# Smaller first conditioning chunks, tokens in eight loads, own chunk normalized later, conditioning broadcast made on the chip

**Profiler page.** The page is one execution under the profiler, slowest core; times in us unless marked ns, Lnnn a source line. Parts: engine busy times, 40 slices in busy tenths (PEclk is TensorE's granted clock), DMA queues, the critical chain, the costliest instruction groups (busy, mean ns, idle before and its releaser), DMA issues.

```text
span 1060.8 us, 12841 instructions; the slowest of 8 cores (1042.3 to 1060.8 us)
## 1 busy us (share of the span) xinstructions
PE 898.0 (85%) x5196; PEld 534.5 (50%) x5196; DVE 416.5 (39%) x874; ACT 205.1 (19%) x341; POOL 94.0 (9%) x68
## 2 busy tenths in 40 slices
PE   0389999899989799889899999899977776767775
PEld 0157766667667677657799984433312211212111
DVE  4646544866875759667785201300000000000001
ACT  5523315113311121221334210101100000000000
POOL 0113222212121111221000000000000000000000
PEclk9889988899899899989999999889999999999998
DMA  9999999698788978887779999999999999999995
GB/s 285 334 312 318 334 325 287 203 293 288 246 289 275 301 270 282 299 297 251 285 260 291 302 329 323 341 327 327 338 324 343 324 344 329 329 338 329 339 330 191
DMA packets 89098, 321.82 MB, mean 303 GB/s; under 512 B 11728, under 2 KB 11856, under 8 KB 88272
## 3 DMA queue, kind: packets, MB, share of 16 engines
q1 hardware_dynamic: 74064, 266.48, 76.5%
q10 hardware_dynamic: 14976, 54.53, 15.5%
HBM read 320.45 MB, written 0.52 MB: 303 GB/s over the span
## 4 chain that ended last, share of the span: by engine, by line
PE 53%; DMA 39%; DVE 5%; issue 1%; ACT 1%; SPq 0%; ACTq 0%; DVEq 0%
DMA ring<-in_w_stream 27%; PE bank L1356 12%; DMA raw<-in_w_stream 6%; PE bank L1478 4%; PE bank L1479 4%; PE bank L1480 4%; DMA ada_w<-in_w_adat 3%; DMA ada_w<-in_w_ada 3%; PE bank L1293 3%; PE bank L1456 3%; PE bank L1529 2%; PE bank L1328 2%; PE bank L1382 2%; PE bank L1513 2%; PE bank L1530 2%; PE bank L1531 2%
## 5 line engine op out<-in xcount | busy, mean ns | idle before, releaser
L1356 PE MATMUL bank<-ring,hid 128*64 128x512 f32 x512 | 137.6, 627 | 53.0 <-DMA ring<-in_w_stream 52.4
L947 DVE SCALAR_TENSOR_TENSOR ada_w<-ada_w,c_row 128x1024 f32<-128x1024 f32 x112 | 145.4, 1309 | 60.8 <-DMA ada_w<-in_w_adat 60.5
L1356 PE MATMUL bank<-ring,xs 128*64 128x512 f32 x512 | 126.5, 626 | 20.4 <-DMA ring<-in_w_stream 17.1
L571 POOL TENSOR_TENSOR lo<-raw,hi 128x512 fp32r<-128x512 f32 x64 | 93.8, 1485 | 401.8 <-ACT hi L603 401.8
L1478 PE MATMUL bank<-hl,hi 128*128 128x512 f32 x320 | 118.4, 370 | 0.0
L1479 PE MATMUL bank<-hl,hi 128*128 128x512 f32 x320 | 111.4, 348 | 0.0
L1480 PE MATMUL bank<-hl,lo 128*128 128x512 f32 x320 | 110.9, 347 | 0.0
L1356 PEld LDWEIGHTS bank<-ring,hid 128*64 128x64 f32 x512 | 26.9, 137 | 158.1 <-DMA ring<-in_w_stream 152.3
L1356 PEld LDWEIGHTS bank<-ring,xs 128*64 128x64 f32 x512 | 33.3, 141 | 100.5 <-DMA ring<-in_w_stream 55.1
L1229 DVE SCALAR_TENSOR_TENSOR x<-bank,mod,x 128x64 f32<-128x64 f32 x16 | 3.4, 277 | 192.2 <-PE bank L1583 192.2
L603 ACT ACTIVATE hi<-raw 128x1024 fp32r<-128x1024 f32 x32 | 33.9, 1060 | 209.9 <-DMA raw<-in_w_gates 103.1
(11 more groups left out here) (189 smaller groups left out, 1163.8 us busy)
## 6 DMA issues: line engine op xcount, KB each, us to landing
ring<-in_w_stream SPq DMA_DIRECT2D x288, 512.0 KB, 19.0
ada_w<-in_w_adat SPq DMA_DIRECT2D x112, 512.0 KB, 6.3
raw<-in_w_stream ACTq DMA_DIRECT2D x86, 512.0 KB, 8.2
ada_w<-in_w_ada SPq DMA_DIRECT2D x64, 512.0 KB, 10.2
raw<-in_w_gates ACTq DMA_DIRECT2D x18, 512.0 KB, 6.0
raw<-in_w_gates SPq DMA_DIRECT2D x14, 512.0 KB, 13.3
x_all<-in_xt SPq DMA_DIRECT2D x4, 1536.0 KB, 16.5
early<-in_w_stream SPq DMA_DIRECT2D x6, 512.0 KB, 11.1
```

The lines of the kernel that those rows point to most:

```text
L571: pool.tensor_tensor(lo_of(u)[:, half], raw_of(u)[:, half], hi_of(u)[:, half].bitcast(F32), ALU.subtract).then_inc(lo_done, 1)
L947: dve.scalar_tensor_tensor(w, w, 1.0, c_row[:, half], ALU.mult, ALU.mult, accum_out=sums[:, n:n + 1]).then_inc(ada_summed, 1)
L1356: mm = pe.matmul(dst[half * OWN:(half + 1) * OWN, :], src[:, 2 * i + half, 0:OWN], raw_of(u)[:, half * HALF:(half + 1) * HALF], start=firs ...
```

**Old kernel.**

| | before |
|---|---|
| time, median of 3 (lowest to highest) | 1070.86 us (1068.86 to 1072.31) |
| profiled execution, slowest core's span | 1060.8 us (cores 1042.3 to 1060.8) |
| busy: PE, VectorE, ScalarE, GpSimd | 898.0, 416.5, 205.1, 94.0 us |
| moved by DMA | 321.82 MB, mean 303 GB/s |
| 50 to 60 us: PE busy, granted clock, DMA share | 3.81 us, 0.50, 0.97 |
| 100 to 150 us: PE busy, granted clock, DMA share | 49.28 us, 0.94, 0.99 |
| 150 to 200 us | 45.99 us, 0.91, 0.90 |
| 200 to 280 us: PE busy | 80.00 us |
| 700 to 1000 us: DMA share | 1.00 |

**Task.**

```python
# x (1, 512, 2048), ctx (1, 256, 2048), c (1, 2048), c_ctx (2048), all float32; one layer
sh1, sc1, g1, sh2, sc2, g2 = split(silu(c) @ w_ada + b_ada, 6)          # w_ada 2048 x 12288
csh1, csc1, ... = split(silu(c_ctx) @ w_ada + b_ada, 6)
h_lat = rms_norm(x, norm1_gain) * (1 + sc1) + sh1
h_ctx = rms_norm(ctx, norm1_gain) * (1 + csc1) + csh1
lat, cx = h_lat @ w_in, h_ctx @ w_in                                     # w_in 2048 x 7168
# group A: u, v -> gelu, v normed, mixed over 128 tokens, u * mixed
# group B: q, i, f_fwd, f_bwd, g -> two gated linear recurrences over all tokens, readout
x = x + g1 * (concat(A, B) @ w_out)
h = rms_norm(x, norm2_gain) * (1 + sc2) + sh2
x = x + g2 * (square(relu(h @ w_ff1)) @ w_ff2)
out = rms_norm(x, final_gain)
```

**Modification.** The conditioning chunks become 1, 1, 2, 2, 2, 2, 2, 2, 1, 1 k-tiles. The tokens come in eight loads of two k-tiles. The last two squares are no longer added by VectorE but summed by TensorE in the same accumulation. The `chunk` and the mask are loaded later, and the chunk's squares, sum, root and scaling are spread over k-tiles 6 to 15 of the gate stage. The reciprocals of the row norms are taken in two parts, of which the second stands behind the copy of the first conditioning sums. The broadcast row `c_row` is no longer loaded: VectorE multiplies the identity with the activated conditioning columns, four products with a matrix of ones spread it over the partitions, ScalarE copies the four banks.

```diff
-CHUNKS = (2,) * 8
+CHUNKS = (1, 1) + (2,) * 6 + (1, 1)
+CHUNK_OF = [j for j, n in enumerate(CHUNKS) for _ in range(n)]
+MADE_AT = {CHUNK_AT[j]: j + 1 for j in range(len(CHUNKS) - 1)}
+X_PIECES = 8
+SUMMED = KT - 2
+OWN_SQUARED, OWN_SUMMED, OWN_ROOT, OWN_SCALED = 6, 7, 9, 10
...
-    UNITS_AMONG_ADA1.setdefault(8 * (8 * _u // len(PAIR_BLOCKS) // 2) + 7, []).append(_u)
+    UNITS_AMONG_ADA1.setdefault(ADA1_AT[CHUNK_OF[8 * _u // len(PAIR_BLOCKS)] + 1] - 1, []).append(_u)
...  SyncE
-            for g in range(4):
-                sp.dma_start(x_all[:, 4 * g:4 * g + 4], xt[:, 4 * g:4 * g + 4]).then_inc(x_landed[g], 16)
-            sp.dma_start(chunk[:], chunk_t).then_inc(chunk_landed, 16)
-            sp.dma_start(mask_f32[:], meet_mask).then_inc(mask_landed, 16)
-            sp.dma_start(c_row[:].rearrange("p a b -> p (a b)"), c_row_in.partition_broadcast(P)).then_inc(c_row_landed, 16)
+            for g in range(X_PIECES):
+                part = slice(g * KT // X_PIECES, (g + 1) * KT // X_PIECES)
+                sp.dma_start(x_all[:, part], xt[:, part]).then_inc(x_landed[g], 16)
...
+                if n == ADA1_AT[3] - 1:
+                    sp.dma_start(mask_f32[:], meet_mask).then_inc(mask_landed, 16)
+                if n == ADA1_AT[OWN_SQUARED // 2] + 3:
+                    sp.dma_start(chunk[:], chunk_t).then_inc(chunk_landed, 16)
...  ScalarE
-            act.activation(sq_chunk[:], chunk[:], ACT.Square).then_inc(squared, 1)
-            act.wait_ge(c_row_landed, 16)
-            act.activation(c_row[:], c_row[:], ACT.Silu).then_inc(c_row_ready, 1)
             act.wait_ge(sums_done, 1)
-            act.activation(rstd_all[:, 0:HALF], bank[0][:], ACT.Sqrt, bias=EPS_COL, scale=1.0 / D)
-            act.activation(rstd_all[:, HALF:], bank[1][:, 0:TOK + P - HALF], ACT.Sqrt, bias=EPS_COL, scale=1.0 / D).then_inc(root, 1)
+            act.activation(rstd_all[:, 0:HALF], bank[0][:], ACT.Sqrt, bias=EPS_COL, scale=1.0 / D).then_inc(root, 1)
+            act.activation(rstd_all[:, HALF:TOK], bank[1][:, 0:TOK - HALF], ACT.Sqrt, bias=EPS_COL, scale=1.0 / D).then_inc(root, 1)
+            act.wait_ge(spread_done, 1)
+            for i, src in enumerate(SPREAD_BANKS):
+                act.activation(c_row[:, i // 2, i % 2 * HALF:(i % 2 + 1) * HALF], src[:], ACT.Copy).then_inc(c_row_ready, 1)
...
                 tokens_hi(kt)
+                if kt == OWN_SQUARED:
+                    act.wait_ge(chunk_landed, 16)
+                    act.activation(sq_chunk[:], chunk[:], ACT.Square).then_inc(own_squared, 1)
+                if kt == OWN_ROOT:
+                    act.wait_ge(own_sums, 1)
+                    act.activation(rstd_own, OWN_SUMS, ACT.Sqrt, bias=EPS_COL, scale=1.0 / D).then_inc(own_root, 1)
+                for k in own_scaled_at(kt):
+                    own_shifted(k)
...  VectorE
+            dve.wait_ge(cs_ready, 1)
+            dve.tensor_tensor(spread[:], IDENT.unsqueeze(1).to_broadcast([P, KT, P]), cs_row[:, 0:KT].unsqueeze(2).to_broadcast([P, KT, P]), ALU.mult).then_inc(spread_made, 1)
-            for kt in range(1, KT):
+            for kt in range(1, SUMMED):
...
-            dve.tensor_reduce(sq_sum[:, TOK:], sq_chunk[:].rearrange("p k t -> p t k"), AX.X, ALU.add).then_inc(sq_added, 1)
-            dve.reciprocal(rstd_all[:], rstd_all[:]).then_inc(rstd_ready, 1)
...
                 dve.tensor_copy(ada1_row[:, 0:n * P], B_ADA1[:, 0:n * P]).then_inc(ada1_rows, 1)
+                if j == 0:
+                    rstd_part(1, slice(HALF, TOK))
+                    dve.wait_ge(rstd_ready, 2)
...
+            rstd_part(0, slice(0, HALF))
             for j in range(len(CHUNKS)):
                 modulation(j)
                 for kt in range(CHUNK_AT[j], CHUNK_AT[j] + CHUNKS[j]):
                     tokens_scaled(kt)
                     if kt > CHUNK_AT[j]:
                         tokens_lo(kt - 1)
+                        own_done_at(kt - 1)
...  TensorE
-            ada1_quad(0, 0)
-            pe.wait_ge(sq_added, KT - 1 + 1)
-            pe.matmul(bank[0][:], ONES, sq_sum[:, 0:HALF], start=True, stop=True)
-            pe.matmul(bank[1][:, 0:TOK + P - HALF], ONES, sq_sum[:, HALF:], start=True, stop=True).then_inc(sums_done, 1)
-            for i in range(1, 4):
+            pe.wait_ge(spread_made, 1)
+            pe.wait_ge(squared, SUMMED - 4)
+            for i, dst in enumerate(SPREAD_BANKS):
+                mm = pe.matmul(dst[:], ONES, spread[:, 4 * i:4 * i + 4].rearrange("p k t -> p (k t)"), start=True, stop=True)
+            mm.then_inc(spread_done, 1)
+            pe.wait_ge(sq_added, SUMMED - 1)
+            for i, part in enumerate((sq_sum[:, 0:TOK], sq[:, SUMMED % 2], sq[:, (SUMMED + 1) % 2])):
+                if i:
+                    pe.wait_ge(squared, SUMMED + i)
+                pe.matmul(bank[0][:], ONES, part[:, 0:HALF], start=(i == 0), stop=(i == 2))
+                mm = pe.matmul(bank[1][:, 0:TOK - HALF], ONES, part[:, HALF:], start=(i == 0), stop=(i == 2))
+            mm.then_inc(sums_done, 1)
+            for i in range(4):
                 ada1_quad(0, i)
             ada1_pick(0)
...
-                if kt % 2 or j + 1 == len(CHUNKS):
+                if kt not in MADE_AT:
                     pair_tile(kt, range(len(PAIR_BLOCKS)))
                 else:
+                    j = MADE_AT[kt]
                     pair_tile(kt, (0,))
-                    ada1_quad(j + 1, 0)
-                    ada1_quad(j + 1, 1)
+                    ada1_quad(j, 0)
+                    ada1_quad(j, 1)
...
+                if kt == OWN_SUMMED:
+                    pe.wait_ge(own_added, 1)
+                    pe.wait_ge(mod1_ready, 2 * CHUNK_OF[kt + 1] + 1)
+                    pe.matmul(OWN_SUMS, ONES, sq_sum[:, TOK:], start=True, stop=True).then_inc(own_sums, 1)
...
-                    pe.wait_ge(in_hi, 3 * KT)
+                    pe.wait_ge(own_ready, KT)
```

More of the change, by code:

```diff
@@ L59, with own_scaled_at @@
 ADA1_QUAD = {ada1_tile(j, k): 4 * j + k // 4 for j in range(len(CHUNKS)) for k in range(KT)}
+CHUNK_OF = [j for j, n in enumerate(CHUNKS) for _ in range(n)]
[3 more added lines that the diff above has]
+OWN_SQUARED, OWN_SUMMED, OWN_ROOT, OWN_SCALED = 6, 7, 9, 10
+def own_scaled_at(kt):
+    return range(KT * (kt - OWN_SCALED) // (KT - OWN_SCALED), KT * (kt + 1 - OWN_SCALED) // (KT - OWN_SCALED)) if kt >= OWN_SCALED else ()
 RAW1, HI1 = 6, 2
@@ L228, in user2_before, with build @@
     return U_RING2 + LASTING[n] if n < len(LASTING) else u - len(LASTING)
-def build(nc, xt, chunk_t, w_stream, w_gates, w_ada1, w_adat, c_row_in, consts, meet_mask, ws_t, bs_row, out):
+def build(nc, xt, chunk_t, w_stream, w_gates, w_ada1, w_adat, consts, meet_mask, ws_t, bs_row, out):
     with ExitStack() as stack:
@@ L282, in build @@
         rstd_all = work("rstd_all", 45.5, [P, TOK + P])
+        rstd_own = rstd_all[:, TOK:]
+        spread = work("spread", 0, [P, KT, P])
         mask_f32 = work("mask_f32", 49, [P, LEVELS, OWN])
-        sq_chunk = late("sq_chunk", 0, [P, KT, P])
+        sq_chunk = nc.alloc_sbuf_tensor_at("sq_chunk", [P, KT, P], F32, offset=keys_at)
         early = [work(f"early{i}", kb, [P, UNIT]) for i, kb in enumerate((59, 63, 67, 20, 24, 28))]
@@ L374, in build @@
         B_ADA1 = B_OWN_A
+        OWN_SUMS = B_ADA1[:, HALF - P:]
+        SPREAD_BANKS = bank[2:6]
         B_ADA = B_OWN_B
@@ L386, in build @@
         raw_landed = [sem(f"raw_landed{i}") for i in range(RAW1)]
-        early_landed = [sem(f"early_landed{i}") for i in range(EARLY)]
         raw2_landed = [sem(f"raw2_landed{i}") for i in range(len(RING2))]
+        early_landed, x_landed = raw2_landed[:EARLY], raw2_landed[EARLY:EARLY + X_PIECES]
         hi_done, lo_done, unit_used = sem("hi_done"), sem("lo_done"), sem("unit_used")
         const_landed, mask_landed, chunk_landed = sem("const_landed"), sem("mask_landed"), sem("chunk_landed")
-        x_landed = [sem(f"x_landed{i}") for i in range(4)]
         ada1_landed = [sem(f"ada1_landed{i}") for i in range(ADA1_SLOTS)]
@@ L400, in build @@
         in_scaled, in_hi, in_lo = sem("in_scaled"), sem("in_hi"), sem("in_lo")
+        own_squared, own_added, own_sums, own_root = sem("own_squared"), sem("own_added"), sem("own_sums"), sem("own_root")
+        own_scaled, own_ready, spread_made, spread_done = sem("own_scaled"), sem("own_ready"), sem("spread_made"), sem("spread_done")
         ada2_rows, ada2_cols, ada2_taken = sem("ada2_rows"), sem("ada2_cols"), sem("ada2_taken")
@@ L405, in build @@
         vg_made, vg_root, vg_ready, mixed, mix_a_ready = sem("vg_made"), sem("vg_root"), sem("vg_ready"), sem("mixed"), sem("mix_a_ready")
-        c_row_landed, c_row_ready, ada_summed, mod2_ready = sem("c_row_landed"), sem("c_row_ready"), sem("ada_summed"), sem("mod2_ready")
+        c_row_ready, ada_summed, mod2_ready = sem("c_row_ready"), sem("ada_summed"), sem("mod2_ready")
         sig_made, gate_ready, prep_done = sem("sig_made"), sem("gate_ready"), sem("prep_done")
@@ L436, in landed @@
```

(92 more changed lines are left out.)

**Effect.** About level: a run takes 0.49% more time than it did.

The changed kernel takes 1076.68 us (median of 8 runs) against 1072.41 us for the kernel before, timed beside it: a ratio of 1.0049, 95% interval 1.0025 to 1.0073. It is slower by 0.5%, about 5 us (the medians lie 4.3 us apart); 1065 us was forecast.

A forecast was written before the change was run, and what follows sets the result against it. The weight stream through full DMA engines was taken as the bound: 3.2 us for the row plus 2 us of slack, about 5 us, perhaps 1 us more, gave 1065 us, 80% range 1057 to 1070.5.

The forecast's parts named there:

- The DMA engines are full ... an earlier start runs into the weights, whose order hardly changes: Gate stage: DMA full from 10 to 150 us, weights and TensorE almost level, so most of the 13 us should not survive.
- the forecast gain: End of the gate stage: about 5 us earlier, from 3.2 us of stream and 2 us of slack.
- First product near 43 us, 13 us earlier: Start of the gate stage: a shorter chain brings TensorE's first gate product from 56.20 us to near 43 us.
- 3.2 us for the conditioning row: Load stream: the conditioning row, 1 MB at 0.325 MB per us, is no longer loaded, a gain of 3.2 us.
- 2 us of slack: Late gate stage: conditioning tiles land near 136 us, TensorE takes their second half at 138.28 us; about 2 us to gain.
- The shift should pass to the ring stage: Behind the gate stage: TensorE is busy without a break to 280 us, so the roughly 5 us pass on to the end.
- The other side: Gate stage: TensorE stalls, its clock falls, own chunk delays projections; costs 4 us more than saved, 1075 us; slower 0.10.

**Why the prediction was wrong.**

**The main cause.** The loss is made by the split of the first conditioning chunk (of two k-tiles) into two chunks of one. With only that undone the kernel took 0.9971 of the time of the kernel before, against 1.0049 with it: 0.78 of a point, about 8 us. With only the small chunks at the end undone it stayed at 1.0063. The split costs in two ways at once. First, the eight buffers for conditioning tiles are then shared by chunks 0 and 1, and chunk 1's four come free only inside k-tile 0, so SyncE cannot ask for more: 16.1 MB moved by 60 us instead of 18.8, of which 1.05 MB is the row no longer loaded. Secondly, 64 products and a modulation that had been done while TensorE idled moved into the gate stage. There only the last block of a k-tile's products covers the chain of pick, sums, scaling and split: two waits of 2.4 and 3.0 us. From the first gate product to the first conditioning products of k-tile 4, core 1 needed 47.4 us instead of 33.5 us. With four more buffers alone that was 42.8 us, the last gate product came at 176.3 us instead of 182.2, and the time was 1.0039 of that before. Chunk 1's products moved ahead of the stage alone only moved the hole in the DMA (1.0056). Both, with chunk 1's pick earlier, made it 38.4 us and 0.9995. How much of the time each of the two ways costs by itself is not settled, as the intervals of single edits overlap that of the changed kernel; what is left from 0.9995 to 0.9971 is open too.

**"The DMA engines are full ... an earlier start runs into the weights, whose order hardly changes."** This step failed. It took the DMA as full because it had been full, and asked only in what order the bytes come. It did not ask what lets each load be issued. A load of a conditioning tile waits until the tile eight places before it has been used; before, all eight tiles of chunk 0 were used as they landed, their products starting between 34.8 and 45.7 us, ahead of the stage. After the change the share of the DMA engines fell to 0.69 and 0.79 from 40 to 60 us on core 1, and the stream lay 1.6 MB behind, about 5 us at 325 GB/s, as much as the forecast gain. The forecast also priced TensorE's own work in the stage at nothing more than before. With the hole in the DMA closed by four more buffers, core 1 still spent 9.3 us more up to k-tile 4 than the kernel before. The forecast wanted the gate stage to end about 5 us earlier; it ended 8.7 us later. Of these, 5.6 us were there at k-tile 4 (94.86 against 89.26 us on core 1); undoing the small last chunks took 3.4 us off the end of the stage, but nothing off the time.

**"First product near 43 us, 13 us earlier."** Measured 47.6 us against 56.2, 8.6 us earlier. The forecast had seen that ScalarE splits the second gate unit ahead of the tokens, and put its landing at 40 us; it landed at 43.0 us, and its split and ScalarE's and VectorE's work on the tokens took 4.6 us more. With that split moved behind the first tokens the product came at 41.9 us and the time fell to 1.0021. The smaller first chunk itself gave little here: with chunks of two everywhere, and all else of the change kept, the first product came at 50.3 us, only 2.7 us later.

**"3.2 us for the conditioning row."** The change without its small chunks took 0.9969, 3.3 us less than before, of the size forecast for the row. Its gate stage ended 2.5 us earlier (171.0 against 173.5 us), where the sum of this term and 2 us of slack had about 5 us. The row was not tried by itself, and this kernel also has the shorter norm chain, so the agreement is not a proof.

**"The shift should pass to the ring stage."** It did for the most part, with the other sign: 8.7 us late at the last gate product and 8.0 us late at 520 us. The two traces come from executions that also differ otherwise, so two kernels traced on one chip are the better measure. With chunk 1's products moved ahead the last gate product came at 180.6 us, with chunks of two everywhere at 171.0 us, and the first product of the stage that takes the values at 531.7 and 524.8 us: of 9.6 us, 6.9 us were left.

**The other side.** The forecast named TensorE stalling between bursts, with a falling clock, at 1075 us, and gave all slower outcomes 0.10. The time was 1076.68, so the size of this rival was right, but its mechanism only in part. TensorE did stall, but less for tiles (1.02 and 0.70 us at k-tile 2 on core 1) than for tokens that VectorE had not finished (2.38 and 2.96 us). The own chunk's late work is all in the kernel that is faster than before, so it cost less than the rest gained. The clock fell too: from 60 to 75 us TensorE was granted 0.84 on core 1, against 0.95 before. But with the quads and the pick moved ahead and four more buffers it was granted 0.77 there, and that kernel took 0.9995, so the clock is not what makes the difference. The first products after the long wait start 0.43 us apart, later ones 0.23 us. The Trainium skill, "TensorE: Matmul & The Clock Gate", section "Wait — 56ns, not 53.3ns?", gives 426.7 and 215.7 ns between starts of 512 columns at 1.2 and 2.4 GHz. The trace agrees at 1.2 GHz; at 2.4 GHz its 0.23 us is about 6% more, and the trace decides for this kernel.

The Trainium skill, "DMA: Bandwidth & Descriptors", section "Rules for kernel authors", says to issue a DMA early and to wait on its semaphore late. Here the issue itself was held back until a buffer was free: SyncE's issue of the second eight conditioning tiles stretched over 22.48 us on the slowest core, against 10.06 us in the kernel before.

**What to carry to other kernels.**

When a first chunk is made smaller so that a stage starts sooner, count two things: how many loads the buffers let you issue before the first use that lies inside the stage, and which work leaves an idle stretch and enters the stage. A DMA share near 1.00 says that there were buffers to fill, not that there always will be. Before shortening a chain, look at what else each engine does first in its order: one split of weights ahead of the tokens cost more of the start (5.7 us) than the smaller chunk gained (2.7 us).

**What the runs showed of the hardware.**

TensorE's two clock levels stand in the conditioning quads: 32 products of 128 columns took 1.08 us in an unbroken run of products, and 1.93 us behind the long wait for the first tokens; 32 of 256 columns took 1.93 us, and 3.64 us at k-tile 2, behind a wait of only 2.96 us and one product block. That short wait for tokens was thus paid a second time in the products behind it. It is not always so: with four more buffers a wait of 2.37 us at k-tile 1 was followed by 32 products of 256 columns in 1.93 us (59.17 us on core 1). The kernel before took 1071 to 1072 us on three occasions and 1062.23 us on another chip, a difference larger than the effect studied; only ratios to a kernel run beside it could be compared.
